# Tokens loaded in four column quarters with a semaphore each, the first weight unit queued behind the first quarter, and the small weights split last

### What does this kernel compute?

```python
def rmsnorm(x, w):
    xf = x.astype(jnp.float32)
    y = xf * lax.rsqrt(jnp.mean(xf * xf, axis=-1, keepdims=True) + EPS)
    return (y * w.astype(jnp.float32)).astype(x.dtype)

def mamba2_mixer(h, w_in, conv_w, conv_b, dt_bias, a_log, d_skip, gate_norm, w_out):
    z, xbc, dt = jnp.split(h @ w_in, [SSM_D_INNER, SSM_D_INNER + SSM_CONV_DIM], axis=-1)
    xbc = jax.nn.silu(causal_depthwise_conv(xbc, conv_w, conv_b))
    ...
    dt = jax.nn.softplus(dt.astype(f32) + dt_bias.astype(f32))
    ...

for i in range(DEPTH):
    h = rmsnorm(x, pre_norm[i])
    ...
    y = mamba2_mixer(h, ...)
    x = x + rmsnorm(y, post_norm[i])
```

### Which lines change?

The transfer of the tokens becomes four, each with a quarter of the columns of all tokens and a semaphore of its own; the columns table and the first weight unit are queued behind the first quarter, the other three weight units behind the last. The first block waits only for the columns table. TensorE waits for a quarter before each second column tile of the turn. GpSimd splits the 48 units first and the small dt weights after them.

```diff
--- before.py
+++ after.py
@@ -99,6 +99,7 @@
         self.banks = [ctx.enter_context(nc.psum_tensor(f"bank{i}", [P, 512], F32)) for i in range(8)]
 
         self.w_loaded = [ctx.enter_context(nc.semaphore(f"w_loaded{i}")) for i in range(RING)]
+        self.x_loaded = [ctx.enter_context(nc.semaphore(f"x_loaded{i}")) for i in range(TT)]
         self.w_high = ctx.enter_context(nc.semaphore("w_high"))
         self.w_split = ctx.enter_context(nc.semaphore("w_split"))
         self.w_held = ctx.enter_context(nc.semaphore("w_held"))
@@ -176,7 +177,7 @@
     n = min(n, total - u0)
     m.streamed += n
     if u0 == 0:
-        for s in range(RING):
+        for s in range(1, RING):
             sp.dma_start(m.ring[:, s, :], w[s]).then_inc(m.w_loaded[s], 16)
         u0, n = RING, n - RING
     if n <= 0:
@@ -592,10 +593,15 @@
 
         @block.sync
         def _(sp):
-            sp.dma_start(m.resid[:, :, :], m.ins["x"].rearrange("(t p) d -> p t d", p=P)).then_inc(loaded, 16)
-            sp.dma_start(m.cols[:, :], m.ins["cols"]).then_inc(loaded, 16)
+            x = m.ins["x"].rearrange("(t p) d -> p t d", p=P)
+            for n in range(4):
+                here = slice(n * D // 4, (n + 1) * D // 4)
+                sp.dma_start(m.resid[:, :, here], x[:, :, here]).then_inc(m.x_loaded[n], 16)
+                if n == 0:
+                    sp.dma_start(m.cols[:, :], m.ins["cols"]).then_inc(loaded, 16)
+                    sp.dma_start(m.ring[:, 0, :], m.ins["weights"][0]).then_inc(m.w_loaded[0], 16)
             stream_weights(m, sp, RING)
-            sp.wait_ge(loaded, 32)
+            sp.wait_ge(loaded, 16)
 
         @block.gpsimd
         def _(pool):
@@ -737,12 +743,14 @@
 
         @block.gpsimd
         def _(pool):
+            split_weights(m, pool, 4 * ZC + CM_T)
             split_small(pool, raw.w, raw.parts, raw.loaded, raw.split)
-            split_weights(m, pool, 4 * ZC + CM_T)
 
         @block.tensor
         def _(pe):
             for k in range(DT):
+                if k % 2 == 0:
+                    pe.wait_ge(m.x_loaded[k // 2], 16)
                 if k >= 4:
                     pe.wait_ge(turn.ready, k - 3)
                 for t in range(TT):
```

### Where does the old version spend its time?

The page is one execution under the profiler, slowest core; times in us unless marked ns, Lnnn a source line. Parts: engine busy times, 40 slices in busy tenths (PEclk is TensorE's granted clock), DMA queues, the critical chain, the costliest instruction groups (busy, mean ns, idle before and its releaser), DMA issues.

```text
span 2753.6 us, 28441 instructions
## 1 busy us (share of the span) xinstructions
PE 2368.6 (86%) x9264; PEld 1543.2 (56%) x9264; DVE 1597.9 (58%) x3380; ACT 698.9 (25%) x1867; POOL 1515.0 (55%) x1058
## 2 busy tenths in 40 slices
PE   7999899899989988879788988889777777777776
PEld 6888678788878857868574444444323223222222
DVE  1166592434430647741358788888778777555555
ACT  2111552215421230041232222222223222111112
POOL 6778377686567733076266665655544545334341
PEclk9999999999999988989899999999999999999999
DMA  3222002222222210013049999999999999999996
GB/s 134 92 92 98 17 4 89 94 98 85 101 77 92 92 38 1 9 36 117 24 176 421 415 421 421 420 420 408 421 421 422 421 421 421 422 421 422 422 421 270
DMA packets 104457, 646.86 MB, mean 235 GB/s; under 512 B 12688, under 2 KB 13072, under 8 KB 38160
## 3 DMA queue, kind: packets, MB, share of 16 engines
q0 software_dynamic: 73728, 536.90, 47.0%
q1 hardware_dynamic: 30336, 107.39, 11.3%
q10 hardware_dynamic: 272, 1.05, 0.1%
HBM read 641.10 MB, written 4.19 MB: 234 GB/s over the span
## 4 chain that ended last, share of the span: by engine, by line
DMA 31%; PE 9%; DVE 6%; POOL 2%; issue 1%; ACT 1%; POOLq 0%; DVEq 0%; ACTq 0%
DMA peer_row<-in_peer_uv,peer_ids 31%; PE bank L3090 7%; DVE peer_row L3035 3%; PE bank L280 2%; POOL peer_row L3012 1%; POOL w_parts L228 1%; ACT peer_diag L3069 1%; PE bank L2784 1%; DVE peer_weight L3027 1%; POOL w_parts L226 0%; DVE peer_top_i L2603 0%; DVE peer_picked L2676 0%; DVE peer_top_v L2599 0%; DVE peer_place L2603 0%; PE bank L2745 0%
## 5 line engine op out<-in xcount | busy, mean ns | idle before, releaser
L3090 PE MATMUL bank<-peer_row,peer_diag 128*128 128x512 f32 x2048 | 969.7, 620 | 263.7 <-ACT peer_diag L3069 262.0
L3012 POOL DMA_INDIRECT peer_row<-in_peer_uv,peer_ids x512 | 587.9, 1148 | 642.6 <-PE bank L3090 601.0
L3090 PEld LDWEIGHTS bank<-peer_row,peer_diag 128*128 128x128 f32 x2048 | 382.1, 195 | 821.3 <-ACT peer_diag L3069 421.1
L3035 DVE CUSTOM_DVE_ANT_0 peer_row<-peer_row,peer_h_tok 128x1024 f32<-128x1024 f32 x512 | 648.5, 1271 | 325.1 <-DMA peer_row<-in_peer_uv,peer_ids 324.2
L207 POOL TENSOR_TENSOR w_parts<-ring,zero 128x1024 fp32r<-128x1024 f32 x156 | 295.6, 1895 | 218.1 <-PE bank L280 110.4
L210 POOL TENSOR_TENSOR w_parts<-ring,w_parts 128x1024 fp32r<-128x1024 f32 x156 | 378.8, 2428 | 27.9 <-POOL w_parts L207 27.9
L3073 ACT ACTIVATE peer_acts<-peer_dots 128x2 f32<-128x2 f32 x256 | 52.1, 204 | 739.0 <-DVE peer_dots L3035 738.9
L3069 ACT ACTIVATE peer_diag<-ident,peer_weight 128x128 f32<-128x128 f32 x512 | 177.4, 394 | 220.8 <-DVE peer_weight L3027 212.0
L256 PE MATMUL bank<-ssm_h_high,w_parts 128*128 128x512 f32 x512 | 159.0, 392 | 0.8 <-DVEq L639 0.8
L256 PEld LDWEIGHTS bank<-ssm_h_high,w_parts 128*128 128x128 f32 x512 | 96.9, 189 | 21.3 <-DVEq L639 1.0
L256 PE MATMUL bank<-hyb_h_high,w_parts 128*128 128x512 f32 x320 | 100.0, 393 | 0.8 <-DVEq L639 0.8
(11 more groups left out here) (551 smaller groups left out, 3810.0 us busy)
## 6 DMA issues: line engine op xcount, KB each, us to landing
ring<-in_weights SPq DMA_DIRECT2D x180, 512.0 KB, 3.2
peer_row<-in_peer_uv,peer_ids POOLq DMA_INDIRECT x512, 25.3
resid<-in_x SPq DMA_DIRECT2D x1, 2048.0 KB, 7.6
out<-resid SPq DMA_DIRECT2D x4, 512.0 KB
xa_mem<-in_mem ACTq DMA_DIRECT2D x1, 1024.0 KB, 4.9
xa_kept<-xa_v_out SPq DMA_DIRECT2D x1, 1024.0 KB
xa_kept<-xa_k_out SPq DMA_DIRECT2D x1, 1024.0 KB
xa_v<-xa_kept SPq DMA_DIRECT2D x1, 1024.0 KB, 5.6
```

Source lines behind the costliest of these rows:

```text
L3012: pool.indirect_dma_start(self.rows[row][:, :], None, self.m.ins["peer_uv"], bass.IndirectOffsetOnAxis(ap=self.choice.ids[:, t, slot:slot ...
L3035: dot = dve.tensor_tensor_reduce(mine, mine, self.tokens(slot_of(j)[0]), 1.0, 0.0, ALU.mult, ALU.add, self.dots[:, h % 4, r:r + 1])
L3090: mm = pe.matmul(self.m.banks[2 * t + half][:, :], self.diag[:, j % (2 * GROUP), :], self.rows[row][:, D + half * 512:D + (half + 1) * 512 ...
```

### What were the times without the change?

| | |
|---|---|
| time, median of 3 runs | 2753.68 us (2752.27 to 2757.15) |
| profiled execution: its own time, its span | 2755.37 us, 2753.6 us |
| mean granted TensorE clock over the span | 0.962 |
| TensorE busy | 2368.6 us (86%) |
| VectorE busy, GpSimd busy | 1597.9 us (58%), 1515.0 us (55%) |
| tokens issued on SyncE's queue | 0.82 us |
| one split, first and second pass (page, mean of 156) | 1895 ns, 2428 ns |
| last unit split in the projection: first pass begins | 276.90 us |
| narrow product with the small weights: begins | 287.44 us |

### Faster or slower?

The edit hardly moved the run time (-0.26%).

The changed kernel takes 2748.85 us (median of 8 runs, 2745.84 to 2749.49) against 2756.16 us for the kernel before, run beside it (8 runs, 2752.27 to 2757.46). The ratio is 0.9974, 95% interval 0.9965 to 0.9984: 7.2 us faster, with an interval of 4.4 to 9.6 us. The profiled execution is the fastest of the eight (2745.84 us, span 2744.1 us), so its span lies 9.5 us under the span of before, more than the medians differ.

What follows compares the result with a forecast made beforehand. The prediction took TensorE's start to bound the kernel: projection near 12 instead of 19.99 us, 8 us gained, clock counted as nothing, later stages only shifting, 2753.7 - 8 = 2745.7 us. It predicted 2745.8 us, range 2742 to 2750.

Steps and rivals of the forecast that it cites:

- both waits: First 20 us before: TensorE idle 4.86 us until GpSimd's first split at 19.94 us; GpSimd waiting until 14.32 us for small weights.
- That the start is on the path and carries to the end: Projection: TensorE busy 174.36 of 175 us, so the 8 us shift carries to its end; later stages only shift.
- The start of the next block: After the first block, which would end on the columns table behind one quarter of the tokens: 5.5 to 6 us.
- The quarters: Token transfers: 512 KB in about 1.3 us each, landing near 4.5, 7.5, 9 and 10 us.
- The first weight unit: Lands near 6 us; its 4.5 us split ends near 10.7 us and no longer sets the projection's start.
- the second: Second weight unit: lands near 11.5 us and is split by 16 us, before TensorE needs it.
- The reserve of 2 to 3 us: Token loads: rows of 1 KB instead of 4 KB may load more slowly and take 2 to 3 us of the gain.
- The end of the turn: TensorE's turn of the tokens ends near 11.5 us, so the projection starts near 12 instead of 19.99 us.
- The clock behind the pause: Projection's first 4.1 us, granted clock 0.59: a shorter gap may give up to 2 us back; counted as nothing.
- That the shifted schedule draws a lower clock and ends slower: Some 1,200 us of matmul stages: one per cent less clock costs 12 us, about 2758 us; chance of slower 0.04.

### Why the prediction held, and where it was off

The change made the kernel 7.2 us faster (ratio 0.9974, interval 0.9965 to 0.9984). The forecast was 2745.8 us, 7.9 us under the 2753.7 us it started from; measured were 2748.85 us, beside 2756.16 us for the kernel before in the same set. So of the 3.1 us between forecast and median, 2.5 us are the kernel before being slower in this set than in the three runs the forecast started from.

**The main cause** is that GpSimd splits the projection's first weight unit before the small dt weights. Before, GpSimd waited until 14.32 us for the small weights, and TensorE stood idle 4.86 us for the split that followed. With those two lines exchanged and nothing else, the kernel took 2747.5 against 2755.7 us, ratio 0.9964 (0.9950 to 0.9978), and the projection began at 15.65 instead of 19.99 us. With all the new loads and the old order it took 2757.7 us, ratio 1.0005 (0.9995 to 1.0014), and the projection began at 22.05 us. The prediction named both waits, but summed them into one start and did not say that the loads are worth nothing without the order, and that they add only 15.65 - 13.99 = 1.7 us on top of it. The times can't resolve that, and one trace each is thin for it: the same 32 transposes of the turn took 5.87 us in the kernel before and 6.39 us with the two lines exchanged.

**That the start is on the path and carries to the end**: right in the main. TensorE is busy 174.36 of 175 us in the convolved part, and with leads at the third weight unit of 7.5, 5.9, 3.9, 3.1 and -3.4 us the ratios gave 7.2, 9.9, 5.0, 3.9 and -1.4 us, each with an interval of some 2.5 to 4 us to either side. The small weights' split at the end cost nothing: it ended at 273.6 us and its product began at 278.4 us.

**The start of the next block, forecast at 5.5 to 6 us**: it was 6.8 us. The first block ends when SyncE has issued its nine transfers, the last at 6.34 us (3.98 + 2.36 in the timeline of the changed kernel), not when the columns table has landed at 5.0 us. In two variants of the changed kernel the last issue ended at 6.49 and 6.70 us and TensorE began at 6.98 and 7.19, the same 0.49 us behind it. The later issues took 0.8 us each where the first took 0.44. This miss held back nothing at first: TensorE had done its two column tiles and stood waiting when the second quarter came.

**The quarters, forecast near 4.5, 7.5, 9 and 10 us**: this is the step that failed. The first landed at 4.6 us (issued 0.82, 3.8 us on the way) and the others at 9.2, 10.8 and 12.2 us. The first weight unit, forecast near 6 us with its split done by 10.7, landed at 7.7 and was split by 12.46 us; the second, forecast at 11.5 and split by 16 us, was split by 18.2 us, still ahead of TensorE at 19.9. From 3 to 6 us the queue moved 338 and 283 GB/s:

```profile
3.00:4.50 1.50, 0.00 (x0) 0.00 (x0) 0.00 (x0) 0.00 (x0) 0.00 (x0) 1.00 1.04 338
4.50:6.00 1.50, 0.00 (x0) 0.00 (x0) 0.00 (x0) 0.00 (x0) 0.00 (x0) 1.00 0.91 283
```

The old single transfer had 374 and 415 GB/s there. The reserve of 2 to 3 us that the forecast set aside was put down to pieces of 1 KB. With 4 KB rows in the same number of transfers the last one still landed at 11.9 us, so the pieces cost some 0.3 us. More came from unevenness: every transfer lands in 16 shares, and behind the first quarter four of them came 1.0 to 1.4 us after the other twelve (the second quarter by 8.0 and at 9.2 us, the last by 11.1 and at 12.2). That fits four 4 KB pieces of the early weight unit, which took 1.16 to 1.31 us and not 0.16. The forecast reckoned with the queue's mean rate, but a quarter counts as landed with its last share. What makes those pieces slow is open. The Trainium skill, DMA: Bandwidth & Descriptors, under Queues, rings and completion order, says that each DMA engine takes the descriptors of one queue in ring order; the traces agree as far as they go: the four late shares are late by about as much in each transfer behind, and with the first unit queued behind the quarters the last quarter landed near 10.8 us instead of 12.2.

**The end of the turn, forecast at 11.5 us**: 14.0 us, 2.5 us late. Of these, 1.8 us are the second quarter, which let TensorE go on at 9.28 us and not at 7.5; the third and last quarter landed 0.3 and 0.5 us before TensorE came to them. The other 0.7 us are the rate: the 24 transposes left took 4.7 us to the first product where the forecast gave them 4.0, as more of the turn ran at TensorE's lower clock. In the kernel before the transposes took 421 ns until 12.9 us, the first 17 of 32, and mostly 273 ns from there; in the changed kernel 27 of 32 took 421 ns or more, though the turn began 2.4 us earlier. The columns of granted clock show 1.00 there, but each trace's first record of the clock is this rise, at 13.0 us before and 13.7 us after; the durations tell what came ahead of it. The turn's transposes in the changed kernel, up to 13.5 us and after (duration ns min/median/max; the two rows overlap by two instructions):

```profile
L432 PE MATMUL bank<-ident,resid x28: 411/421/477, 6.8 to 13.4; 128*128 128x128 f32 x28
```

```profile
L432 PE MATMUL bank<-ident,resid x6: 272/290/421, 13.2 to 14.0; 128*128 128x128 f32 x6
```

So the start moved by 6.0 us and not by 8.

**The clock behind the pause, counted as nothing**: it was worth 1.5 us. The first unit took 7.45 us at a mean granted clock of 0.78 before and 5.91 us at 1.00 after. With the pause of the old kernel filled by 42 transposes whose results nobody used, and the start unmoved, the unit took 5.92 us. The Trainium skill, TensorE: Matmul & The Clock Gate, in its part on the clock gate, has the array's clock at half rate or full according to how busy it was of late; the trace agrees, with 0.50 behind a pause of 4.86 us and 1.00 without one.

The two misses have opposite signs, -2.0 and +1.5 us, and that is why the sum came out at 7.5 us, near the 8 forecast: that is luck and no proof of the terms. It mattered for the range too. Without the 1.5 us of the clock the median of 2748.85 us would have been about 2750.4 (an estimate from these figures), just outside the forecast range of 2742 to 2750.

**That the shifted schedule draws a lower clock and ends slower**: it did not. The mean clock of the runs lies between 0.957 and 0.963, and between 0.957 and 0.962 in the 33 runs of the kernel before that stood beside the experiments. What differs is single falls of the clock. In the profiled pair, behind the same pauses of 0.78 and 0.84 us at the join of the two parts of the projection, the clock fell before and not after, for another 1.6 us. Seven of eight traces lack this fall, three of them from variants of the kernel before with all its loads unchanged. So it is most likely the luck of one execution and not the change's work, which isn't proven, as the interval of 4.4 to 9.6 us would allow a gain of 9.1 too. It is a good part of why the spans differ by 9.5 us and the medians by 7.3.

### What carries over to other kernels?

At a start, follow both roads to the first product, data and weights, and find the one that ends last: an engine that handles small things first may be holding the large road, and here two exchanged lines gave what the whole change did. An earlier load pays only as far as the next road allows: moved alone it gained nothing, since its consumer waited for something else, which it pushed back in the queue. And price the pause itself beside the time it lasts: behind 4.86 us of waiting TensorE paid 1.5 us more at the lower clock. Where a large transfer is cut in pieces, ask for the last share of each and not for the mean rate: here the second quarter was three quarters there at 8.0 us and whole at 9.2, and TensorE waited for the whole.

### What did the runs show of the hardware?

- Behind a pause of 2.03 us in TensorE's work the clock fell to 0.50 in the one trace that has it. Behind pauses of 0.78 and 0.84 us with a 1.16 us stretch between them it fell in one trace and stayed at 1.00 in seven, with the same work around them.
- At the start of the program TensorE's 128x128 float32 transposes took 421 ns each, and 273 ns once the clock had risen, which was at 13.0 us in the kernel before and at 10.3 to 16.3 us in its variants.
- In the packet records of the traces a piece of 4 KB took 159 to 166 ns on its DMA engine in steady state and one of 1 KB 46 to 51 ns, so 1 KB pieces need 1.1 to 1.3 times the time for the same bytes. In the first 6 us single pieces took far longer: up to 0.66 us near 2 us in the kernel before, and 1.16 to 1.31 us for four pieces of the weight unit queued early, near 5 us in the changed kernel.
- The first three transfers took SyncE 0.42 to 0.49 us each to issue, the last three of the changed kernel's first block 2.36 us together; with many short transfers the issuing itself holds up a block's end.
